# Overlapped loads into one tile, paired exponentials and late chain tails in a hybrid attention layer

### What does this kernel compute?

```python
mod = c @ w_ada[l] + b_ada[l]
shift, scale, gate = jnp.split(mod, 3, axis=-1)
h = rmsnorm(x, norm_gain[l]) * (1.0 + scale[:, None, :]) + shift[:, None, :]
proj = h @ w_in[l]
...
y_a = (o_a * jax.nn.silu(sb_z)) @ w_branch_a[l]
...
def latent_attention(q_nope, q_pe, k_nope, k_pe, v):
    scale = 1.0 / math.sqrt(MLA_QK_DIM)
    ...
        sc = (jnp.einsum('bhqd,bhkd->bhqk', qn, k_nope)
              + jnp.einsum('bhqr,bkr->bhqk', qp, k_pe)) * scale
        ...
        p = jax.nn.softmax(jnp.where(causal, sc, -jnp.inf), axis=-1)
        return jnp.einsum('bhqk,bhkd->bhqd', p, v)
...
merged = jax.nn.sigmoid(g_a) * y_a + jax.nn.sigmoid(g_b) * y_b
x = x + gate[:, None, :] * (merged @ w_out[l])
return rmsnorm(x, final_norm_gain)
```

### What was edited?

Loads into a tile no longer wait for earlier loads into the same tile; whoever reads the tile waits for all of them. In MLA a head's four chains run one after the other; two key blocks go to a pair of banks, and one exponential covers both. The end of a chain (logarithm, exponential, multiply) is put behind the first scores of the next, and chains alternate between two output banks. The preparation of the next head's queries is spread over more rounds. In the last stage the weight loads stand first in the program and in another order, and the first gate weights have a key of their own.

```diff
-    def _deps(self, E, reads, writes, extra=()):
+    def _deps(self, E, reads, writes, extra=(), dma_accum=False):
         deps = list(extra)
         for b in reads:
-            ev = self.last_w.get(b)
-            if ev is not None:
+            for ev in self.last_w.get(b, ()):
                 deps.append(ev)
         for b in writes:
-            ev = self.last_w.get(b)
-            if ev is not None:
+            for ev in self.last_w.get(b, ()):
+                if dma_accum and ev[0] == "d":
+                    continue
                 deps.append(ev)
...
         for b in writes:
-            self.last_w[b] = ev
+            r = self.readers.get(b)
+            had_readers = bool(r and (r[0] or r[1]))
+            if dma_accum and not had_readers:
+                self.last_w[b] = [e for e in self.last_w.get(b, ()) if e[0] == "d"] + [ev]
+            else:
+                self.last_w[b] = [ev]
             self.readers[b] = ({}, [])
...
-        self._deps(Q, reads, writes, ex)
+        self._deps(Q, reads, writes, ex, dma_accum=True)
...
-        self._record(ev, reads, writes)
+        self._record(ev, reads, writes, dma_accum=True)
...
-            p_sb = [[C2b([128, 512], BF16) for _ in range(2)] for _ in range(2)]
+            p_sb = C2b([128, 2, 2, 512], BF16)
...
                     TT("dve", Qh[64:96, qc * 512:(qc + 1) * 512], tq1[64:96, :], tq2[64:96, :], ALU.add,
                        reads=["tq1", "tq2"], writes=[qk_])
                     yield
+                    yield
+                    yield
...
-            def mla_chain(h, g, s):
+            def mla_parts(h, g, ci):
...
-                zb = [3 * s, 3 * s + 1]
-                ob = 3 * s + 2
+                ob = 4 + ci % 2
...
+                def qk(j):
+                    zb = 2 * (j % 2)
+                    kz = "zp%d" % (j % 2)
+                    lo = chain_cols(g, units[2 * j])[0] * 128
+                    for c in range(2):
+                        kb = units[2 * j + c]
+                        c0, masks = chain_cols(g, kb)
+                        assert c0 * 128 == lo
+                        MM(bk[zb + c][:, lo:512], Kh[0:96, kb * 128:(kb + 1) * 128], Qh[0:96, g * 512 + lo:(g + 1) * 512],
+                           True, len(masks) == 0, reads=[kk, qk_], writes=[kz])
+                        for mi, (cb, which) in enumerate(masks):
+                            MM(bk[zb + c][:, cb * 128:(cb + 1) * 128], ident, m_mla[which], False, mi == len(masks) - 1, writes=[kz])
+                    ACT(p_sb[:, j % 2, :, lo:512], bkpair(zb)[:, :, lo:512], AF.Exp, reads=[kz], writes=["p%d" % (j % 2)],
                         scale=sm_scale)
...
+                def rounds(stepper):
+                    for j in range(nP):
+                        if j + 1 < nP:
+                            qk(j + 1)
+                        lo = chain_cols(g, units[2 * j])[0] * 128
+                        for c in range(2):
+                            kb = units[2 * j + c]
+                            MM(bk[ob][:, lo:512], vl[:, kb, :], p_sb[:, j % 2, c, lo:512], False, True,
+                               reads=["p%d" % (j % 2), "Vm"], writes=[ko])
+                        stepper()
...
-                slots = [[mla_chain(h, 0, 0), mla_chain(h, 3, 0)], [mla_chain(h, 1, 1), mla_chain(h, 2, 1)]]
-                if h + 1 < 8:
-                    slots.append([prep_head(h + 1)])
-                run_slots(slots)
+                prep = prep_head(h + 1) if h + 1 < 8 else iter(())
+
+                def stepper(prep=prep):
+                    next(prep, None)
+
+                for g in (3, 2, 1, 0):
+                    prologue, rounds, tail = mla_parts(h, g, ci)
+                    ci += 1
+                    prologue()
+                    if prev_tail is not None:
+                        prev_tail()
+                    rounds(stepper)
+                    prev_tail = tail
+                for _ in prep:
+                    pass
+            prev_tail()
...
+            for k in range(8):
+                S.dma("pool", WG[:, k, 0:512], w3[:, k, SBZ:SBZ + 512], writes=["WGz"])
+                S.dma("pool", WG[:, k, 512:1024], w3[:, k, MLAZ:MLAZ + 512], writes=["WGz"])
+            for k in range(8):
+                S.dma("pool", WG[:, k, 1024:3072], w3[:, k, GA:GA + 2048], writes=["WGg"])
+            for k in range(4):
+                S.dma("pool", WA[:, k, :], w_a[k * 128:(k + 1) * 128, :], writes=["WA"])
+                S.dma("pool", WB[:, k, :], w_b[k * 128:(k + 1) * 128, :], writes=["WB"])
+            for k in range(8):
+                S.dma("pool", WO[:, k, :], w_out[k * 128:(k + 1) * 128, :], writes=["WO"])
+
             S.dma("sp", fg_bc, fg_row.broadcast_to([128, D]), writes=["fg_bc"])
...
-            for k in range(8):
-                S.dma("pool", WG[:, k, 0:512], w3[:, k, SBZ:SBZ + 512], writes=["WG"])
-                S.dma("pool", WG[:, k, 512:1024], w3[:, k, MLAZ:MLAZ + 512], writes=["WG"])
-                S.dma("pool", WG[:, k, 1024:3072], w3[:, k, GA:GA + 2048], writes=["WG"])
-                S.dma("pool", WO[:, k, :], w_out[k * 128:(k + 1) * 128, :], writes=["WO"])
-            for k in range(4):
-                S.dma("pool", WA[:, k, :], w_a[k * 128:(k + 1) * 128, :], writes=["WA"])
-                S.dma("pool", WB[:, k, :], w_b[k * 128:(k + 1) * 128, :], writes=["WB"])
-
             S.barrier()
```

More of the change, by code:

```diff
@@ L80, in _deps, with _record @@
             self._wait(E, ev)
-    def _record(self, ev, reads, writes):
+    def _record(self, ev, reads, writes, dma_accum=False):
         for b in reads:
@@ L734, in mla_chain @@
                 vl = Vm[:, :, h // 2, bp:bp + 128]
-                zb = [3 * s, 3 * s + 1]
-                ob = 3 * s + 2
+                ob = 4 + ci % 2
                 ko = "bk%d" % ob
                 units = list(range(8 * g + 7, -1, -1))
[L739 to L752, removed]
-                        scale=sm_scale)
@@ L755, in mla_chain @@
[L755 to L766, removed]
@@ L767, in mla_chain @@
-                ACT(rinv[bp:bp + 64, :], lnl[bp:bp + 64, :], AF.Exp, reads=["lnl"], writes=["rinv"], scale=-1.0)
-                TT("dve", obT[bp:bp + 64, cc, g * 512:(g + 1) * 512], bk[ob][bp:bp + 64, :], rinv[bp:bp + 64, :], ALU.mult,
-                   reads=[ko, "rinv"], writes=["obT"])
+                nP = len(units) // 2
+                def qk(j):
[11 more added lines that the diff above has]
+                    ACT(p_sb[:, j % 2, :, lo:512], bkpair(zb)[:, :, lo:512], AF.Exp, reads=[kz], writes=["p%d" % (j % 2)],
+                        scale=sm_scale)
@@ new lines, in prologue @@
+                def prologue():
+                    MM(bk[ob][:, :], zeros_bf, ckvn[:, 0, 0:512], True, True, reads=["zeros"], writes=[ko])
+                    qk(0)
+                def rounds(stepper):
[8 more added lines that the diff above has]
+                        stepper()
@@ L771, in build_program, with tail @@
+                def tail():
+                    ACT(lnl[bp:bp + 64, :], bk[ob][lb:lb + 64, :], AF.Ln, reads=[ko], writes=["lnl"])
+                    ACT(rinv[bp:bp + 64, :], lnl[bp:bp + 64, :], AF.Exp, reads=["lnl"], writes=["rinv"], scale=-1.0)
+                    TT("dve", obT[bp:bp + 64, cc, g * 512:(g + 1) * 512], bk[ob][bp:bp + 64, :], rinv[bp:bp + 64, :], ALU.mult,
+                       reads=[ko, "rinv"], writes=["obT"])
+                return prologue, rounds, tail
             for _ in prep_head(0):
@@ L775, in build_program @@
                 dump("QhT0", QhT[0][0:96, :], [96, NQ], reads=["QhT0"])
+            prev_tail = None
+            ci = 0
             for h in range(8):
-                slots = [[mla_chain(h, 0, 0), mla_chain(h, 3, 0)], [mla_chain(h, 1, 1), mla_chain(h, 2, 1)]]
-                if h + 1 < 8:
-                    slots.append([prep_head(h + 1)])
-                run_slots(slots)
+                prep = prep_head(h + 1) if h + 1 < 8 else iter(())
[12 more added lines that the diff above has]
+            prev_tail()
             dump("obT", obT.rearrange("p a b -> p (a b)"), [128, 4 * NQ], reads=["obT"])
@@ L846, in build_program @@
                             MM(bk[b][:, :], WG[:, k, off + cc * 128:off + (cc + 1) * 128], hTd[:, k, :], k == 0, k == 7,
-                               reads=["WG", hkd], writes=["bk%d" % b])
+                               reads=["WGz", hkd], writes=["bk%d" % b])
                         si = cc % 2
@@ L855, in build_program @@
                         MM(bk[bga][:, :], WG[:, k, 1024 + n * 128:1024 + (n + 1) * 128], hTd[:, k, :], k == 0, k == 7,
-                           reads=["WG", hkd], writes=["bk%d" % bga])
+                           reads=["WGg", hkd], writes=["bk%d" % bga])
                     for k in range(8):
                         MM(bk[bgb][:, :], WG[:, k, 2048 + n * 128:2048 + (n + 1) * 128], hTd[:, k, :], k == 0, k == 7,
-                           reads=["WG", hkd], writes=["bk%d" % bgb])
```

(1 more changed line is left out.)

### Where does the old version spend its time?

The page is one execution under the profiler, slowest core; times in us unless marked ns, Lnnn a source line. Parts: engine busy times, 40 slices in busy tenths (PEclk is TensorE's granted clock), DMA queues, the critical chain, the costliest instruction groups (busy, mean ns, idle before and its releaser), DMA issues.

```text
span 2643.2 us, 30807 instructions; the slowest of 8 cores (2625.2 to 2643.2 us)
## 1 busy us (share of the span) xinstructions
PE 2062.6 (78%) x9180; PEld 828.5 (31%) x9180; DVE 882.4 (33%) x1101; ACT 1445.6 (55%) x2280; POOL 97.6 (4%) x150
## 2 busy tenths in 40 slices
PE   3468881788899999999999956888888840879785
PEld 3434440333333333333332312333333310334332
DVE  3023331322333333334334346232222011354453
ACT  0044441445678787779889843666666811232331
POOL 1100001000000000000000011000000001000000
PEclk9998885888899999999999979888888865889898
DMA  4332223100000000000000010000000066321111
GB/s 100 85 101 83 68 68 60 48 1 1 1 1 1 1 1 1 1 1 1 1 1 1 1 42 1 1 1 1 1 1 1 1 144 128 46 96 48 48 64 48
DMA packets 33422, 85.85 MB, mean 32 GB/s; under 512 B 6768, under 2 KB 12016, under 8 KB 33264
## 3 DMA queue, kind: packets, MB, share of 16 engines
q1 hardware_dynamic: 18144, 60.19, 7.1%
q0 software_dynamic: 15120, 23.70, 5.1%
HBM read 89.22 MB, written 8.39 MB: 37 GB/s over the span
## 4 chain that ended last, share of the span: by engine, by line
PE 50%; ACT 18%; DMA 12%; issue 11%; DVE 8%; ACTq 0%; DVEq 0%; POOL 0%; POOLq 0%; SPq 0%
PE psall L229 49%; ACT arena L233 18%; DMA arena<-w_in 11%; DVE arena L236 5%; DVE arena L244 2%; PE psall L403 1%; DVE arena L241 1%; DMA arena<-xq 0%; DVE arena L891 0%; ACTq L61 0%; DMA arena<-xf 0%; DVE arena L240 0%; DMA arena<-w_uq 0%; DVEq L61 0%; DMA arena<-w_ukv 0%
## 5 line engine op out<-in xcount | busy, mean ns | idle before, releaser
L229 PE MATMUL psall<-arena 128*128 128x512 bf16 (+13 forms) x8668 | 2005.2, 377 | 442.8 <-DVE arena L236 151.7
L233 ACT ACTIVATE arena<-psall 128x512 bf16<-128x512 f32 (+6 forms) x1508 | 972.9, 691 | 689.8 <-PE psall L229 621.6
L229 PEld LDWEIGHTS psall<-arena 128*128 128x128 bf16 (+5 forms) x8668 | 790.6, 111 | 1652.8 <-issue 1221.5
L236 DVE TENSOR_TENSOR arena<-arena 128x1024 bf16<-128x1024 f32 (+6 forms) x447 | 449.6, 1006 | 637.7 <-PE psall L229 458.8
L233 ACT ACTIVATE arena<-arena 128x1024 bf16<-128x1024 f32 (+7 forms) x606 | 449.3, 744 | 315.5 <-DMA arena<-xf 111.4
L236 DVE TENSOR_TENSOR arena<-psall,arena 128x512 f32<-128x512 f32 (+4 forms) x271 | 182.8, 686 | 605.4 <-ACT arena L233 355.7
L244 DVE CAST arena<-psall 64x512 bf16<-64x512 f32 (+2 forms) x184 | 117.4, 638 | 189.8 <-PE psall L229 180.4
L403 PE MATMUL psall<-arena 128*128 128x128 bf16 x512 | 60.3, 258 | 108.7 <-DVE arena L240 61.0
L240 DVE TENSOR_SCALAR arena<-arena 128x1024 bf16<-128x1024 f32 (+4 forms) x86 | 59.5, 691 | 184.2 <-ACT arena L233 170.7
L233 ACT ACTIVATE arena<-psall,arena 128x512 bf16<-128x512 bf16 (+1 forms) x76 | 58.0, 764 | 82.3 <-PE psall L403 50.3
L403 PEld LDWEIGHTS psall<-arena 128*128 128x128 bf16 x512 | 38.2, 111 | 132.3 <-issue 129.5
(11 more groups left out here) (15 smaller groups left out, 16.4 us busy)
## 6 DMA issues: line engine op xcount, KB each, us to landing
arena<-xq SPq DMA_DIRECT2D x48, 512.0 KB, 4.3
arena<-xf SPq DMA_DIRECT2D x32, 512.0 KB, 3.8
arena<-w_ada SPq DMA_DIRECT2D x24, 512.0 KB, 8.7
out<-arena POOLq DMA_DIRECT2D x16, 512.0 KB, 3.0
arena<-w_in POOLq DMA_DIRECT2D x8, 512.0 KB, 6.0
arena<-w_in POOLq DMA_DIRECT2D x24, 128.0 KB, 3.1
arena<-w_in POOLq DMA_DIRECT2D x8, 256.0 KB, 4.0
arena<-w_out POOLq DMA_DIRECT2D x8, 256.0 KB, 7.3
```

The costliest lines, as they stand in the source:

```text
L229: return S.op("pe", lambda e: e.matmul(out, lhsT, rhs, start=start, stop=stop, skip_group_check=True), reads=reads, writes=writes)
L233: return S.op("act", lambda e: e.activation(out, in_, func, **kw), reads=reads, writes=writes)
L236: return S.op(eng, lambda e: e.tensor_tensor(out, in0, in1, op), reads=reads, writes=writes)
```

### How fast was the old version?

| | us |
|---|---|
| time before, median of 2 runs | 2646.84 (2641.48 to 2652.2) |
| profiled execution, own time | 2645.1 |
| its span, slowest core | 2643.2 |
| PE busy | 2062.6 (78%) |
| ACT busy | 1445.6 (55%) |
| DVE busy | 882.4 (33%) |
| POOL busy | 97.6 (4%) |

### Did it help?

New time over old: 0.9533, so faster.

| | before | after |
|---|---|---|
| time, median, us | 2643.43 | 2519.19 (2516.1 at the lowest) |
| ratio to before, 95% interval | | 0.9533 (0.9509 to 0.9557) |
| profiled span, slowest core, us | 2643.2 | 2515.7 |
| granted TensorE clock, mean of that core | 0.886 | 0.911 |

The kernel became 4.7% faster, about 124 us. Three loads mark the stages in every trace: the first block of x (projections begin), w_ukv (MLA begins) and the final gain (last stage begins).

A forecast was written before the change was run, and what follows sets the result against it. It took TensorE to be held by serial weight loads in three stretches and by chain tails in MLA attention. Gains of 45 + 38 + 45 + 65 = 193 us lead from 2647 to about 2454 us, range 2395 to 2520.

The forecast's parts named there:

- Weights at the start: Before the first token block, fetched at 133.1 us: overlapped loads leave the modulation work, ending near 88 us, a gain of 45.
- Second weight set: Second set of w_in weights, 396.5 to 454.0 us: 16 loads take about 20 us instead of 58, a gain of 38.
- Last stage: Weight wait to 2257.2 us: gate matmuls and norm end at about 2207 us before any weight is needed; gain 45 of 50.
- the contention: Last stage: more contention and the later gate weights keep some of the wait, so 45 of the 50 us are counted.
- Attention: MLA: two output banks and a late tail remove most of TensorE's 73.8 us idle behind VectorE's multiply; 65 us counted.
- nearly balanced: MLA round: four matmuls of about 0.23 us each against one paired exponential of at most 1.19 us, nearly in balance.
- The other side: MLA with one chain: rounds without overlap, about 2.3 us for 320 rounds, cost some 200 us, giving 2650 us; given little chance.

### Why was the prediction right in direction and too hopeful in size?

**The outcome's main cause.** The kernel became 124 us faster (2643.43 to 2519.19) mostly because loads into one tile no longer wait for each other. With that part alone, attention and load order left as before, the span fell by 96 us (2633.6 to 2537.2, medians of the cores); with the attention rewrite alone it fell by 32 (to 2601.7). The prediction said 2454 us, a gain of 193 in four terms, with a range of 2395 to 2520: the time is inside by 0.8 us, which is luck, and the gain was two thirds of the forecast. All four terms were too large, the attention by the most.

**Weights at the start: 45 forecast, 32 came.** The first x block moved from 130.2 to 97.9 us. As forecast, the serial weight loads left the path and the modulation stayed on it. But it was forecast to end 18 us earlier, at about 88 us, and ended 9 earlier (105.8 to 96.7, medians of the cores). Its w_ada loads did start early, at 7.8 us and not at 25.6, but they took longer, 11.7 us from issue to landing and not 9.8, and two waits of 20.4 and 12.2 us for them stand in the chain of one core. That the weights beside them are the reason was not tested at this place.

**Second weight set: 38 forecast, 36 came.** Sixteen loads took 57.5 us one by one and 21.4 us together. "DMA: Bandwidth & Descriptors" of the Trainium skill, section "Anatomy of one DMA", puts a cost of about 2 us on each load, most of it waiting for the completion; the trace agrees in so far as each load of this serial set took 2.6 to 4.7 us; how much of that was completion it does not show.

**Last stage: 45 forecast, 32 came.** The prediction put the end of gate sum and norm at about 2207 us; the trace of before has it at 2195, some 70 us after MLA, so the removable wait was 62 us and not 50. But with all weights in flight the gate sum and the norm themselves became slower: the gate sum ended 60 us after MLA and not 43 (medians of the cores), and the first gate product (the first matmul with the gate weights) came at 94, right behind the norm. When the later weights were held back until the gate was summed, the gate sum ended at 41 us and the product came at 74, and the stage fell from 483.0 to 469.0. From the gate sum to the norm's end it stayed slow, 31 us where it had been 23, now with the held weights loading beside the x blocks; that part was not tested apart. The prediction did name the contention, and gave it too little. The same page of the Trainium skill, section "Issuing engines are not separate DMA queues", says that loads of all issuers end up interleaved on the same 16 DMA engines; the run with the later weights held agrees, with w_ada loads of SyncE landing in 6.1 us instead of 10.3 (medians) once GpSimd's were held. Placing the loads first and reordering them did nothing measurable: without that the stage took 481.7 us.

**Attention: 65 forecast, 29 came; this is the step that failed.** The prediction took the 73.8 us in which TensorE waited for VectorE at the chain ends as time to be won. It called a round nearly balanced, four matmuls of 0.23 us against one exponential of at most 1.19, and put nothing for the difference, up to 0.27 us of TensorE's time in each round. The chain-end waits did go. But TensorE's idle time in MLA's rounds went from 92.8 to 101.7 us: where it had waited 1.4 us for exponentials, it now waited 97.5, and a steady round took 1.17 us. Only one chain runs at a time, and each pair of banks goes through a ring of exponential (1.03 us), value products and scores (1.04) and two hand-overs, 2.35 us for two rounds. Putting the scores ahead of the value products, with a third buffer, took MLA from 544.8 to 483.5 us: the ring cost 61 us, and the gain that the prediction counted on is in it.

What MLA did win, it won by another way than the prediction said: TensorE's busy time in the rounds fell by 38 to 42 us for the same matmuls (408 to 366 on one core), with a granted clock of 0.97 instead of 0.90. Before, the clock fell behind the long chain-end waits (0.83 and 0.75 in the two windows of 4 us from 1842 to 1850 us, at a wait of 2.78 us; 0.50 from 1874 to 1878, after waits of 1.98 and 1.09). When the changed kernel was made to wait for every tail again, the clock went to 0.86, the busy time to 415 us and MLA to 620.9. So it is the late tails with the second output bank that make the rewrite a gain: without them MLA took longer than its 573.5 us before the change. "TensorE: Matmul & The Clock Gate" of the Trainium skill, section "What's actually happening", says that the chip lowers TensorE's clock when it has been idle of late; these windows agree. Pairing, running one chain at a time and the spread preparation of queries were not run apart from each other, nor the late tails apart from the second bank.

**The other side.** The prediction feared that with one chain each round would run exponential, value products and scores without overlap, about 2.3 us. That sequence is there, the ring of 2.35 us, but two pairs of banks run it side by side, as the prediction trusted, so a steady round took 1.17 us. The price it put on the fear does not add up: 320 rounds of 2.3 us are 736 us, 235 more than the 501 of the rounds before, and with the other three gains of 128 that is about 2750 us and not 2650.

### What carries over to other kernels?

Loads into disjoint parts of one tile need no order among themselves; give the reader the list of all of them, and look in the chain of waits for runs of single transfers with an issue gap between them. When such loads are then set free together, ask what else is loading at that moment and on the path: that load pays. And before counting an engine's idle time as a gain, follow the ring of waits that will be the next limit, and look at the clock: a wait can cost as much behind it as in it.

### What did the runs show of the hardware that was not expected?

Short and long waits of TensorE were not alike. In the steady rounds of the changed kernel it waited 0.41 us once in every two rounds, and the granted clock stood at 1.00; standing still for some 2.4 us at each of 32 chain ends (78.3 us in all) brought the mean to 0.86 and lengthened the matmuls by 42 to 49 us, more than the 28 to 33 us of idle time that came with it.

Exponentials of 128x1024 take 1022 ns each by the profile, yet eight in a row took 7.70 us, 0.96 us apart: one starts before the one ahead is done. "ScalarE: Activation LUTs" of the Trainium skill, section "What ACT_TABLE_LOAD costs", states an overlap of about 93 ns for back-to-back activations; the trace has a little less, (8 x 1.022 - 7.70) / 7 = 0.07 us.
